# Transposing the normalised conv of two groups by DMA instead of TensorE

### What does this kernel compute?

```python
xn = rms_norm(h, norm1_g)
z = einsum('bsd,de->bse', xn, w_in)          # 1024 -> 2048
y_a = gmlp_spatial_gating(z[..., :1024])     # gelu, LN(v), mix of 128 positions, u * (...)
# y_b: conv branch
a, g = split(z[..., 1024:], 2)
c = a * sigmoid(g)
c = causal_depthwise_conv(c, width=31) + conv_b
y_b = silu(layer_norm(c, ln_g, ln_b))        # LN over the 512 channels of a token
h = h + concat([y_a, y_b]) @ w_out
h = h + swiglu(rms_norm(h, norm2_g))         # hidden 2816
y = rms_norm(h, final_norm_g)
```

### What was edited?

For groups 0 and 1 (`CONV_BY_DMA`), SyncE issues four DMA transposes that write the normalised conv straight into `yTb`, after the first half of the next conv's loads and ahead of two stores of h. E2 is left out for these groups. Their SiLU works in place on `yTb`, between the second and third GELU of u rather than ahead of the last tanh. In all groups, F takes the conv half of the channels first and waits for the gMLP half chunk by chunk.

```diff
+CONV_BY_DMA = (0, 1)
+E2_DONE = {2: 0, 3: 4}
...
+            def transpose_conv(g):
+                for j in range(4):
+                    sp.wait_ge(s["a_cn"], 4 * g + j + 1)
+                    if g >= 1:
+                        sp.wait_ge(s["p_F"], 4 * g)
+                    sp.dma_start_transpose(out=yTb[:, :, 128 * j:128 * j + 128], in_=cn[j][:]).then_inc(s["d_cnT"], 16)
...
                 load_hs(g, 0)
                 if g == NG - 1:
                     transpose_tile(1 + NT + 2)
+                if g - 1 in CONV_BY_DMA:
+                    transpose_conv(g - 1)
                 store_h(g, 2)
                 store_h(g, 3)
...
-                pe.wait_ge(s["v_ya"], 4 * g + 4)
                 pe.wait_ge(s["a_si"], 4 * g + 4)
                 for hf in range(2):
-                    for ec in range(8):
+                    for ec in (4, 5, 6, 7, 0, 1, 2, 3):
+                        if ec < 4:
+                            pe.wait_ge(s["v_ya"], 4 * g + ec + 1)
...
-                    for k in range(4):
-                        stage_E2(g, k)
+                    if g not in CONV_BY_DMA:
+                        for k in range(4):
+                            stage_E2(g, k)
                     z_b(i, 3)
...
             def c_normal(t):
-                if g >= 1:
-                    act.wait_ge(s["p_E2"], 4 * g)
+                if g - 1 in CONV_BY_DMA:
+                    act.wait_ge(s["d_cnT"], 64 * g)
+                elif g >= 1:
+                    act.wait_ge(s["p_E2"], E2_DONE[g - 1] + 4)
...
             def silu_conv(g, k):
-                act.wait_ge(s["p_E2"], 4 * g + 2 * (k // 2) + 2)
-                if g >= 1:
-                    act.wait_ge(s["p_F"], 4 * g)
-                act.activation(out=yTb[:, k, :], in_=bank16(E2_BANKS[k])[:, lo:lo + 512], func=AF.Silu,
+                if g in CONV_BY_DMA:
+                    src = yTb[:, k, :]
+                    act.wait_ge(s["d_cnT"], 64 * (g + 1))
+                else:
+                    src = bank16(E2_BANKS[k])[:, lo:lo + 512]
+                    act.wait_ge(s["p_E2"], E2_DONE[g] + 2 * (k // 2) + 2)
+                    if g >= 1:
+                        act.wait_ge(s["p_F"], 4 * g)
+                act.activation(out=yTb[:, k, :], in_=src, func=AF.Silu,
...
                     tanh(glu_of(i, 2), ZB_BANKS[2][0])
-                    for k in range(4):
-                        silu_conv(g, k)
+                    if g not in CONV_BY_DMA:
+                        for k in range(4):
+                            silu_conv(g, k)
                     tanh(glu_of(i, 3), ZB_BANKS[3][0])
                 for h in range(4):
+                    if h == 2 and g in CONV_BY_DMA:
+                        for k in range(4):
+                            silu_conv(g, k)
                     gelu_u(i, h)
```

More of the change, by code:

```diff
@@ L38 @@
     "d_g2", "d_g3", "d_wa_0", "d_wa_1", "d_wb_0", "d_wb_1", "d_wd_0", "d_wd_1", "d_hsth", "d_hst0", "d_hst1", "d_hst2", "d_hst3", "d_hs0", "d_hs1",
-    "d_T0", "d_T1", "d_y0", "d_y1", "d_y2", "d_y3",
+    "d_T0", "d_T1", "d_cnT", "d_y0", "d_y1", "d_y2", "d_y3",
     "a_sq1", "a_T", "a_gv", "a_gu", "a_th", "a_thh", "a_cT", "a_cn", "a_si", "a_sq2", "a_sl", "a_sq3",
@@ L536, in stage_F @@
                 pe.wait_ge(s["d_wout"], 16)
-                pe.wait_ge(s["v_ya"], 4 * g + 4)
                 pe.wait_ge(s["a_si"], 4 * g + 4)
                 for hf in range(2):
-                    for ec in range(8):
+                    for ec in (4, 5, 6, 7, 0, 1, 2, 3):
+                        if ec < 4:
+                            pe.wait_ge(s["v_ya"], 4 * g + ec + 1)
                         side = yaT[g % 2][:, ec, :] if ec < 4 else yTb[:, ec - 4, :]
                         ins = pe.matmul(bank(b + hf), lhsT=side[:, 128 * j:128 * j + 128],
-                                        rhs=wout[:, ec, 512 * hf:512 * hf + 512], start=(ec == 0), stop=(ec == 7))
+                                        rhs=wout[:, ec, 512 * hf:512 * hf + 512], start=(ec == 4), stop=(ec == 3))
                 ins.then_inc(s["p_F"], 1)
```

### What did one profiled run look like?

How to read it: one execution, slowest core, us unless ns; L and a number is a source line. 1 busy time by engine, 2 the same in 40 slices (tenths; PEclk the granted TensorE clock), 3 DMA queues, 4 the chain that set the end, 5 groups by cost and what they waited for, 6 DMA issues and landing times.

```text
span 728.5 us, 11003 instructions; the slowest of 8 cores (721.6 to 728.5 us)
## 1 busy us (share of the span) xinstructions
PE 689.7 (95%) x3694; PEld 319.2 (44%) x3694; DVE 313.0 (43%) x372; ACT 181.5 (25%) x296; POOL 91.1 (12%) x214
## 2 busy tenths in 40 slices
PE   3989899899989899999999999999999999999994
PEld 1444444444444454444444444444444444444441
DVE  3665256255435245533333333333343434335657
ACT  4333453363343243001010111010101010113233
POOL 3122223222202021010100000100010000001112
PEclk9999999999989999999999999999999999999998
DMA  8979985073059815285242000530006300001224
GB/s 195 172 215 197 185 156 156 18 149 73 24 111 145 134 39 93 52 147 106 40 85 50 1 0 1 106 68 1 1 1 116 58 1 1 1 0 80 96 112 177
DMA packets 50998, 61.26 MB, mean 84 GB/s; under 512 B 31969, under 2 KB 42337, under 8 KB 49794
## 3 DMA queue, kind: packets, MB, share of 16 engines
q1 hardware_dynamic: 46482, 36.97, 20.9%
q0 software_dynamic: 4464, 23.59, 18.7%
HBM read 66.29 MB, written 10.52 MB: 105 GB/s over the span
## 4 chain that ended last, share of the span: by engine, by line
PE 81%; DMA 9%; DVE 3%; issue 2%; ACT 2%; POOL 1%; SPq 1%; DVEq 0%; POOLq 0%; ACTq 0%
PE psall L557 41%; PE psall L570 20%; PE psall L448 5%; PE psall L542 4%; PE psall L506 4%; DMA arena<-h_scratch 3%; DMA arena<-x 3%; PE psall L472 3%; PE psall L493 2%; DMA arena<-w_in 2%; DMA arena<-arena 1%; PE psall L517 1%; PE psall L528 1%; DVE arena L844 1%; ACT arena L676 1%
## 5 line engine op out<-in xcount | busy, mean ns | idle before, releaser
L557 PE MATMUL psall<-arena 128*128 128x512 bf16 x1408 | 316.9, 379 | 0.4 <-issue 0.4
L557 PEld LDWEIGHTS psall<-arena 128*128 128x128 bf16 x1408 | 137.6, 98 | 166.4 <-issue 1.1
L570 PE MATMUL psall<-arena 128*128 128x512 bf16 x704 | 164.8, 379 | 1.2 <-DVE arena L921 1.2
L915 DVE TENSOR_TENSOR arena<-arena,psall 128x512 bf16<-128x512 f32 x88 | 60.5, 687 | 188.1 <-PE psall L557 180.2
L921 DVE TENSOR_TENSOR arena<-arena,psall 128x1024 f32<-128x1024 f32 x80 | 97.6, 1221 | 87.9 <-PE psall L570 87.8
L753 ACT ACTIVATE arena<-psall 128x512 f32<-128x512 f32 x88 | 52.2, 594 | 326.2 <-PE psall L557 326.2
L570 PEld LDWEIGHTS psall<-arena 128*128 128x128 bf16 x704 | 68.7, 98 | 85.0 <-issue 2.6
L676 ACT ACTIVATE arena<-arena 128x1024 bf16<-128x1024 f32 (+1 forms) x49 | 51.7, 1056 | 99.5 <-DVE arena L921 47.1
L326 POOL TENSOR_SCALAR arena<-arena 128x1 f32<-128x1 f32 (+1 forms) x81 | 23.0, 283 | 314.0 <-ACT arena L676 230.1
L448 PE MATMUL psall<-arena 128*128 128x512 bf16 x256 | 59.6, 389 | 1.4 <-ACT arena L707 1.3
L542 PE MATMUL psall<-arena 128*128 128x512 bf16 x256 | 56.1, 379 | 1.4 <-DVE arena L907 1.4
(11 more groups left out here) (57 smaller groups left out, 285.0 us busy)
## 6 DMA issues: line engine op xcount, KB each, us to landing
arena<-h_scratch SPq DMA_DIRECT2D x32, 270.0 KB, 6.5
arena<-x SPq DMA_DIRECT2D x16, 512.0 KB, 11.0
y<-arena SPq DMA_DIRECT2D x16, 512.0 KB, 2.6
arena<-w_gate POOLq DMA_DIRECT2D x8, 512.0 KB, 7.8
arena<-w_up POOLq DMA_DIRECT2D x8, 512.0 KB, 11.2
arena<-w_in POOLq DMA_DIRECT2D x3, 1024.0 KB, 18.2
arena<-w_down POOLq DMA_DIRECT2D x3, 1024.0 KB, 7.5
arena<-w_down POOLq DMA_DIRECT2D x2, 1280.0 KB, 17.8
```

The costliest lines, as they stand in the source:

```text
L557: ins = pe.matmul(bank(bk), lhsT=wt[:, 1024 * c + 128 * dc:1024 * c + 128 * dc + 128], rhs=hnT[g][:, dc, :], start=(dc == 0), stop=(dc == 7))
L570: ins = pe.matmul(bank(bk + hf), lhsT=actT[ui % 2][:, c, 128 * j:128 * j + 128], rhs=wdb[p % 2][:, 1024 * c + 512 * hf:1024 * c + 512 * hf ...
L915: dve.tensor_tensor(out=actT[ui % 2][:, c, :], in0=sl[m % 2], in1=bank(PU_BANKS[m % 2]), op=ALU.mult).then_inc(s["v_act"], 1)
```

### How long did it take before?

| what | before |
|---|---|
| time, median of 3 runs | 729.28 us (729.05 to 731.16) |
| profiled execution: its time | 730.11 us |
| profiled execution: span of its slowest core | 728.5 us (cores 721.6 to 728.5) |
| busy share: TensorE matmul, VectorE, ScalarE, GpSimd | 95%, 43%, 25%, 12% |
| granted TensorE clock, eight cores | 0.988 to 0.994 |
| chain that ended last, TensorE's share | 81% |
| issue of one transposing DMA of 128x1024 on SyncE's queue, median of the 12 from 60 to 220 us | 1.218 us |

### What did the forecast say?

The prediction took TensorE, busy 95% of the span, as the bound. It added 5 us for the first pass and 0 for the second to 729.3 us, and took 734.0 us, between 729.3 and 739.0.

### Did it help?

Slower: a run takes 1.3% more time than it did.

The changed kernel takes 739.19 us (median of 4 runs, 738.05 to 742.2). Its ratio to the kernel before, timed beside it, is 1.0128 (95% interval 1.0102 to 1.0155), which is 9.3 us of 729.28 us. Ratios and medians here leave out the runs of either kernel in which the cores of one die ran at a lower clock than the others. The profiled execution took 738.05 us against 730.11 us before. The spans of its cores were 728.0 to 736.5 us against 721.6 to 728.5 us, and the slowest core is now core 5 where it was core 1.

The account below looks back on a forecast made before the run.

Parts of the forecast that it names:

- TensorE was to get through the u-projection about 3.4 us earlier: First pass: with E2's 13 + 3 transposes off TensorE, the u-projection was to be done at 97.5 instead of 100.86 us.
- The last transpose was to land at 101 to 104 us and the projection to start at 105 to 108 us, 4 to 7 us late: First pass: DMA transposes queue behind conv loads on SyncE; a 1.28 us table load and 2.79 us SiLU follow.
- The first pass was to lose 5 us: First pass: late output projection, delayed transfers on SyncE's queue and residual sums waiting for GELUs, counted as +5 us.
- In the second pass about nothing was to be won or lost: Second pass: conv load issued 15.5 us ahead of the projection, which was to start at 157.5 to 160.6 us, against 159.09.
- the sum: Both passes: 729.3 + 5 + 0 is 734.3 us, taken as 734.0 since part of the first delay can overlap idle time.
- This knock-on effect: First pass, SyncE's queue: stores of h, second conv load and transposes of next x tiles delayed; included in the +5 us.

Follow-up runs that it names:

- E2: Not a run: the kernel's second transposition on TensorE, 13 + 3 transposes in the first pass, which the change takes off TensorE for two of four groups.
- E1: Not a run: a stage of transposes on TensorE in each pass; its start is the common point from which the passes are compared.

### Why the prediction had the direction and missed the size

**The main cause.** In the first pass the new DMA transposes stand in SyncE's list behind 1.08 MB of conv loads (four of 270 KB), which went out at 91.79 us on the slowest core. So the transposes were issued from 93.69 us, although the last normalised tile was ready at 87.5 us, and then took 6.7 us to land (median of that core; 5.6 to 6.7 us by core). ScalarE's table load and SiLU of 4.2 us could start only behind the last one, and TensorE waited 8.6 us for the output projection (7.2 to 8.8 us by core). Behind the wait TensorE's clock was at 1.2 GHz, a granted clock of 0.50, for the first 5.5 us of that projection. With the transposes moved ahead of the loads, and nothing else changed, they landed in 2.3 us, the projection started as early as in the kernel before, and the ratio fell from 1.0128 to 1.0040.

**The forecast** was 734.0 us, between 729.3 and 739.0, slower with 0.76. The kernel was slower, at 739.19 us. The direction was right; the loss of 9.3 us by the ratio is about twice the 4.7 us that were forecast, and the time lies just above the range.

- *TensorE was to get through the u-projection about 3.4 us earlier.* Partly right, and without effect. In the first pass it was ready at 100.1 us on the core profiled after, 1.5 us earlier counted from E1, because the u-projection now waited 2.6 us for a gated product whose staging buffer was still being stored. Since the projection behind it waited for the SiLU anyway, this cost nothing.
- *The last transpose was to land at 101 to 104 us and the projection to start at 105 to 108 us, 4 to 7 us late.* Right in the main. It landed at 104.4 us and the projection started at 108.7 us on the slowest core, each just past its range; over the eight cores the start came 4.2 us later, counted from E1 (28.60 against 24.41). The trace of the kernel before had the parts: one transposing DMA that stood behind a conv load had taken 7.6 us to land where the median was 3.0.
- *The first pass was to lose 5 us.* Too low: it lost 6.5 us. The missing part is in the projection itself, 15.87 us against 13.87.
- *In the second pass about nothing was to be won or lost.* The start was right, 0.8 us earlier than before; the pass still lost 0.9 us, because its projection took 15.50 us against 13.81.
- **The step that failed** is the sum: it priced the wait by its length alone, and counted the matmuls behind it at their old 13.8 us. After the waits of 8.6 and 4.4 us on the slowest core the granted clock was 0.50 in the first 5.5 us of the first projection and 0.66 around the start of the second, and by the medians over the cores the two projections took 2.0 and 1.7 us more, 3.7 us in all. With that term the forecast loss would have been 8.4 us instead of 4.7, inside the ratio's interval (7.4 to 11.3 us). With 50 spare matmuls filling most of the two waits, and the SiLU as late as before, both projections took 14.0 us at a granted clock of 1.00 and the ratio fell from 1.0128 to 1.0053, about 5.5 us. What is left, 0.53% or 3.9 us, is close to the 4.7 us that were forecast without any price for the clock.

The Trainium skill has this rule: the page "TensorE: Matmul & The Clock Gate", section "HAM oscillation — how this bites in real kernels", tells of a matmul kernel whose waits for DMA let the clock fall, so that each new block of work starts cold. The trace agrees, though TensorE waits for ScalarE here: the granted clock was 0.50 behind the wait of 8.6 us, and 1.00 where the wait was filled.

The two remedies overlap and were not run together: moving the transposes ahead shortens the wait that the spare matmuls fill, so their gains may not be added. Moving the transposes ahead did not give back everything, for two reasons. A wait of 2.27 us was left, since the table load and the SiLU still come ahead of the projection, and behind it the clock fell on four of the eight cores in the first pass: their first 48 matmuls took 12.2 us, where they took 10.75 us at a granted clock of 1.00. And the same queue carries the transposes of the next x tiles: on the slowest core of that run the last block of the projection waited 2.97 us for a residual sum that such a tile held up, against at most 1.38 us in the kernel before. This knock-on effect was named in the forecast but not priced apart.

With only the second group changed the kernel measured 1.0007 times the kernel before (0.9987 to 1.0028), so the loss is that of the first group, as far as a difference can show it: the first group alone was not run. With only the projection's new order of channels it measured 0.9975, so the order has no part in it.

What stays open: the profiled execution was 7.9 us over its counterpart of before, while the ratio of all runs says 9.3 us. The two passes account for 7.4 us by their medians (6.5 + 0.9); where the rest lies is not known. Nor do the runs show when a short wait lowers the clock: the wait of 2.27 us did so on four cores of eight, and with only the second group changed, waits of 3.5 and 3.7 us did not on two cores, while one of 3.1 us did on another.

### What carries over to other kernels?

Work that moves from a busy engine to a DMA is priced by the chain that the consumer then waits for: place in the issuing queue, the landing behind the transfers ahead of it, and what must still run after it. Place such a transfer ahead of bulk loads that nobody needs yet, and then look at what now stands behind it. When a change makes TensorE wait for several microseconds, price the wait twice: once by its length and once by the matmuls behind it at half clock (2.0 and 1.7 us here), and look at the granted clock of the stretch right behind the wait.

### What did the runs show of the hardware?

- A transposing DMA of 128x512 took about as long to issue as one of 128x1024: 1.212 us (median of 8 after the change) against 1.218 us (median of 12 before it). The half-size tiles saved no issue time, and the four of the first group held SyncE's queue for 6.24 us.
- The same transposes took 2.3 us to land on a core where they stood ahead of the conv loads and 6.7 us on one where they stood behind them (medians of 8). The Trainium skill's page "DMA: Bandwidth & Descriptors", section "Two DMAs through the same engine are not ordered", says that within one queue of one DMA engine descriptors start in order; the two medians agree with that.
- Filling two waits with 50 matmuls of no use made the kernel faster by 0.75%: behind them the clock stayed at 2.4 GHz (granted 1.00), where behind the unfilled wait of the first pass it had been at 1.2 GHz (0.50).
- A wait of 2.27 us for ScalarE was followed by a granted clock of 0.57 to 0.64 in the next 4 us on four cores, and of 1.00 on the other four cores of the same execution.
